# The routing's row buffers inside the output weight's home, with two tiles read ahead

## The chip, the cores and the metric

The kernel runs on one core of one Trainium2 chip. The metric is device microseconds of the whole program, lowest being best. A core has a matmul engine (PE, with its weight load PEld), a vector engine (DVE), a scalar engine (ACT), GpSimd (POOL) and a sync engine (SP). SP computes nothing: it waits on semaphores and issues DMAs, one after the other, from one queue of instructions. All engines run their own instruction stream and meet only at semaphores.

## The reference

One decoder layer over 2048 tokens of width 1024: a mixer (gated linear attention and retention), then a mixture of experts.

```python
h = rmsnorm(x, norm1) * (1.0 + sc1) + sh1
x = x + g1 * hybrid_mixer(h, positions, w_in, w_gk2, b_gk, gla_onorm, ret_onorm, w_out)
h = rmsnorm(x, norm2) * (1.0 + sc2) + sh2
x = x + g2 * moe_ffn(h, w_router, b_router, w_gu, b_gu, w_down, b_down)   # top 4 of 32 experts
return rmsnorm(x, norm_f)
```

`hybrid_mixer` ends with `o @ w_out`, where `o` has shape (2048, 1024). `moe_ffn` picks four experts per token by `h @ w_router + b_router`, weighs them by a softmax, and adds up the four experts' results.

## The kernel before, in words

The 2048 tokens are 16 tiles of 128 rows. The program has three phases, with a barrier of all engines between them.

- The entry phase multiplies by `w_in` and writes the result to memory (up to about 753 us).
- The mixer phase walks the 16 tiles. In each tile DVE makes `o_out` (L1200, `output`), SP stores it to the memory tensor `mixed` (L972, `store`), and one sixteenth of `w_out` is scaled and split into a high and a low part: POOL scales (L1029), ACT makes the high part (L1130), DVE the low part (L1253, `out_weights_lo`, counted by `w_lo_done`). The unsplit weight lies in the tile `raw`, whose second half holds the rows 512 to 1023 of `w_out`; the split parts lie in `split`. After the last tile SP waits until the stores have landed (L1000), and the barrier follows.
- The token phase starts with the routing, again over 16 tiles. PE multiplies the rows of `mixed` with the split weight (transposes L1745, products L119 to L121 into the bank `acc`). DVE adds the rows of `x` (`residual`, L1584, two halves a tile, counted by `x2`), ACT and DVE make the norm and `h2` (L1518 to L1523, L1629, L1631), PE multiplies by the router weight (L1781), DVE picks the four best and their places, POOL writes these to memory (L1489). DVE also makes the first rows of the result (`first_rows`, L1591, into one of two buffers `yi`), which SP stores (L1455, `store_y`). Then the experts run, group after group, from 1220 us to 3935 us, with weights that SP streams into `raw` in eight pieces of 512 KB.

In a trace a tile that shares memory with another is shown under one name: `rou_yi` is `yi` or `bd`, `rou_x` is `x`, `x2` or `g2`, and `rou_h` is `h2` or `norm2`.

What orders the work around the change is written out by hand. On SP, at the start of the routing, stand in this order: two loads of `o` (L1433), nine setup loads (router weight, biases, modulation rows, `norm2`; L1441 to L1447), two loads of `x` (L1437), then the loop over the tiles (`load_o` waits for the transposes that read the buffer, `load_x` for `x2`, `store_y` for `yi`). After the loop come the eight pieces of the first expert's weight (L1468), and then the stores of `yi` for the last four tiles, 12 to 15. On DVE the last tile's step is: `residual(15, 1)`, `first_rows(14)`, `h2` of tile 15, the list of places of tile 14, the router's choice of tile 15. `first_rows(14)` waits until the store of tile 12 has left its buffer (`y_out`, L1589 to L1591).

Of the kernel before, what the change touches and what calls it, by code (L numbers as in the profile page):

```python
# [19 lines left out]
P = 128  # L20
# [7 lines left out]
D = 1024  # L28
S = 2048
NT = S // P  # L30
# [93 lines left out]
def for_tiles(eng, step):  # L124


    for u in range(2):
        step(u, u, 0)
    with eng.Fori(1, NT // 2 - 1) as j:
        for u in range(2):  # L130
            step(j * 2 + u, u, j)
    for u in range(2):
        step(NT - 2 + u, u, NT // 2 - 1)
# [735 lines left out]
def phase_mixer(nc, k, A, keep):  # L869
# [63 lines left out]
    with nc.Block() as block:  # L933

        @block.sync
        def _(sp):
# [59 lines left out]

            for_tiles(sp, step)
            store(NT - 1, 1)
            for u in range(2):
# [367 lines left out]
def routing_programs(nc, k, A, keep):  # L1367
# [22 lines left out]
    sh2, A2 = (k.sb(n, [P, D]) for n in ("sh2", "A2"))  # L1390
    o, x = k.sb("o", [P, 2, D]), k.sb("x", [P, 2, D])
    ohi, olo = (k.sb(n, [P, 2, KD, P], F32R) for n in ("o_hi", "o_lo"))
# [27 lines left out]
    keep["table_t"] = table_t  # L1420
    o_in = [k.sem(f"o_in{s}") for s in range(2)]
    x_in = [k.sem(f"x_in{s}") for s in range(2)]
    o_t = keep["o"].rearrange("(t p) n -> p t n", p=P)
# [5 lines left out]
    def sync(sp):  # L1429

        def load_o(i, u):
            sp.wait_ge(ev["t1"], i + 1)
            sp.dma_start(o[:, u], o_t[:, bass.ds(i + 1, 1)]).then_inc(o_in[u], 16)  # L1433
# [4 lines left out]

        for u in range(2):
            load_o(u, u)  # L1440
        sp.dma_start(wr[:], A["w_router"].rearrange("o (s p) e -> p (o s) e", p=P)).then_inc(setup_dma, 16)  # L1441
# [5 lines left out]
        sp.dma_start(norm2[:], row(A["norm2"])).then_inc(setup_dma, 16)  # L1447
        for u in range(2):
            load_x(u, u)

        def store_y(t, u):
# [14 lines left out]

        for n in range(RAW):
            sp.dma_start(raw[:, n], expert_piece(A, 0, n)).then_inc(first_in, 16)  # L1468
        for t in range(NT - 4, NT):
            store_y(t, t % 2)  # L1470
# [25 lines left out]
    def scalar(act):  # L1496
# [3 lines left out]
        def first_weights_hi(n):  # L1500
            act.wait_ge(first_in, RAW * 16)
            nc.scalar.copy(first[:, 0, n * SK:(n + 1) * SK], raw[:, n]).then_inc(first_hi, 1)
# [45 lines left out]
        for_tiles(act, step)  # L1548
        act.wait_ge(h2_out, 16 * (NT + 1))
        act.sem_inc(rows_left, 1)  # L1550

# [1001 lines left out]
def program(nc, A, out):  # L2553
# [4 lines left out]
    with ExitStack() as ctx:  # L2558
# [18 lines left out]
        with ExitStack() as mixing:  # L2577
# [18 lines left out]
            keep["raw"] = kw.sb("raw", [P, 2, KD, N])  # L2596
            keep["split"] = kw.sb("split", [P, 4, KD, N], F32R)
            run(phase_mixer)

# [22 lines left out]
```

## Time and profile before

| what | value |
|---|---|
| three runs | 3978.67, 3974.34, 3974.16 us, median 3974.34 |
| the profiled execution | 3978.82 us, its span 3976.8 us |
| granted PE clock, mean | 0.981 of full speed |
| PE busy | 3791.2 us, 95% of the span |
| DVE busy | 2500.3 us, 63% |
| last store of the mixer, issue | 917.24 us |
| first instruction of the routing | 921.10 us |
| last tile's `residual` | 1175.62 us |
| first matmul work of the experts | 1220.49 us |

PE is busy for nearly all of the span, so the page's shares say little about a change of a few microseconds. Two stretches have PE idle: from 911.65 to 925.08 us around the barrier between mixer and routing, and between 1176 and 1220 us, where the last tile's routing has to end before the first expert can begin. These are read instruction by instruction.

### The profile page before, as it was taken

To read this page: it belongs to the slowest core of one execution; us is meant where nothing else is said; L and a number is where in the kernel's file an instruction comes from. 1 tells how busy PE (TensorE), PEld (TensorE's weight loads), DVE (VectorE), ACT (ScalarE), POOL (GpSimd) and SP (SyncE) were. 2 spreads that over 40 slices of the span, in tenths; PEclk is the share of its full clock that TensorE was granted. 3 is DMA by queue.
4 is the path that set the end of the run, shared out by engine and by line. 5 is a ranking of instruction groups with operands and counts; after the bars stand their busy time and mean duration, and the time that the engine had idled before them with its cause. 6 is when DMAs were issued, how large, how long until landed. Compare 5 with 4: busy or idle time off the path is not lost.

```text
span 3976.8 us, 67030 instructions
## 1 busy us (share of the span) xinstructions
PE 3791.2 (95%) x17917; PEld 3113.0 (78%) x17918; DVE 2500.3 (63%) x3917; ACT 1614.8 (41%) x2355; POOL 657.3 (17%) x712
## 2 busy tenths in 40 slices
PE   8999999898997999999999999999999999999995
PEld 5888788787876778878877878878888878888774
DVE  5363343696776786576577678587656565756764
ACT  3222321573223454354355454364334344433443
POOL 0110110111221211111111212122111102211301
PEclk9999999899998999999999999999999999999997
DMA  6342441664345797587588788597577566666755
GB/s 250 137 147 87 152 145 67 228 229 149 139 148 169 225 349 224 157 280 232 148 285 296 226 276 265 169 313 256 177 211 223 174 225 196 229 180 189 226 189 193
DMA packets 373240, 811.29 MB, mean 204 GB/s; under 512 B 31435, under 2 KB 31620, under 8 KB 368149
## 3 DMA queue, kind: packets, MB, share of 16 engines
q1 hardware_dynamic: 318210, 659.75, 48.1%
q0 software_dynamic: 49744, 133.33, 13.6%
q10 hardware_dynamic: 5220, 17.36, 1.1%
q8 instruction: 37, 0.61, 0.1%
q14 instruction: 29, 0.24, 0.0%
HBM read 704.36 MB, written 105.97 MB: 204 GB/s over the span
## 4 chain that ended last, share of the span: by engine, by line
PE 58%; DVE 8%; issue 5%; DMA 2%; DVEq 2%; ACT 1%; SPq 0%; POOL 0%; POOLq 0%; ACTq 0%
PE tok_bank_acc L119 15%; PE tok_bank_acc L121 15%; PE tok_bank_acc L120 15%; DVE weights_split L2173 2%; PE tok_bank_acc L2423 2%; PE tok_bank_acc L2424 2%; DVE weights_first L2173 2%; PE tok_bank_ta L2351 1%; PE rou_bank_acc L119 1%; PE rou_bank_acc L121 1%; PE rou_bank_acc L120 1%; PE tok_bank_tx L2343 1%; DMA weights_raw<-in_w_gu 1%; PE rou_bank_sm L1781 1%; DVE tok_a_lo L2270 1%
## 5 line engine op out<-in xcount | busy, mean ns | idle before, releaser
L2073 ACT CAST weights_split<-weights_raw 128x1024 fp32r<-128x1024 f32 x468 | 477.3, 1057 | 398.0 <-PE tok_bank_acc L121 271.3
L2173 DVE TENSOR_TENSOR weights_split<-weights_raw,weights_split 128x1024 fp32r<-128x1024 f32 x468 | 545.6, 1218 | 29.2 <-ACT weights_first L2073 13.9
L2173 DVE TENSOR_TENSOR weights_first<-weights_raw,weights_first 128x1024 fp32r<-128x1024 f32 x464 | 538.0, 1217 | 8.3 <-ACT weights_first L2073 8.2
L2073 ACT CAST weights_first<-weights_raw 128x1024 fp32r<-128x1024 f32 x464 | 472.7, 1051 | 141.6 <-PE tok_bank_acc L121 91.5
L2053 POOL DMA_INDIRECT y_rows<-tok_act_row,tok_token x110 | 205.8, 1871 | 1957.3 <-DVE tok_act_row L2289 1922.3
L119 PE MATMUL tok_bank_acc<-weights_first,weights_split 128*128 128x512 f32 x1120 | 448.2, 400 | 8.9 <-DVE weights_first L2173 6.4
L119 PE MATMUL tok_bank_acc<-weights_split 128*128 128x512 f32 x1120 | 439.2, 392 | 2.8 <-DVE weights_split L2173 1.6
L121 PE MATMUL tok_bank_acc<-weights_first,weights_split 128*128 128x512 f32 x1120 | 438.0, 391 | 0.0
L120 PE MATMUL tok_bank_acc<-weights_first,weights_split 128*128 128x512 f32 x1120 | 437.0, 390 | 0.0
L121 PE MATMUL tok_bank_acc<-weights_split 128*128 128x512 f32 x1120 | 436.2, 389 | 0.0
L120 PE MATMUL tok_bank_acc<-weights_split 128*128 128x512 f32 x1120 | 435.9, 389 | 0.0
L119 PE MATMUL ent_bank_acc<-ent_w_hi,ent_h_hi 128*128 128x512 f32 x896 | 356.5, 398 | 1.4 <-DVE ent_w_lo L610 1.2
L120 PE MATMUL ent_bank_acc<-ent_w_lo,ent_h_hi 128*128 128x512 f32 x896 | 351.4, 392 | 0.0
L121 PE MATMUL ent_bank_acc<-ent_w_hi,ent_h_lo 128*128 128x512 f32 x896 | 351.1, 392 | 0.0
L2097 ACT CAST tok_a_hi<-tok_bank_ta 128x512 fp32r<-128x512 f32 (+1 forms) x158 | 88.8, 562 | 452.9 <-PE tok_bank_ta L2351 452.9
L2079 ACT CAST weights_split<-tok_bank_tx 128x512 fp32r<-128x512 f32 (+1 forms) x158 | 81.2, 566 | 431.3 <-PE tok_bank_tx L2343 431.3
L119 PEld LDWEIGHTS tok_bank_acc<-weights_first,weights_split 128*128 128x128 f32 x1120 | 211.0, 188 | 53.5 <-issue 11.1
L119 PEld LDWEIGHTS tok_bank_acc<-weights_split 128*128 128x128 f32 x1120 | 210.3, 188 | 49.8 <-issue 5.6
L119 PE MATMUL tok_bank_acc<-weights_first,tok_a_hi 128*128 128x512 f32 x560 | 229.1, 409 | 20.3 <-DVE tok_a_lo L2270 12.9
L121 PEld LDWEIGHTS tok_bank_acc<-weights_first,weights_split 128*128 128x128 f32 x1120 | 210.8, 188 | 45.0
L121 PEld LDWEIGHTS tok_bank_acc<-weights_split 128*128 128x128 f32 x1120 | 210.2, 188 | 44.4
L120 PEld LDWEIGHTS tok_bank_acc<-weights_split 128*128 128x128 f32 x1120 | 210.4, 188 | 42.6
(393 smaller groups left out, 6982.9 us busy)
## 6 DMA issues: line engine op xcount, KB each, us to landing
weights_raw<-in_w_gu SPq DMA_DIRECT2D x624, 512.0 KB, 6.8
weights_raw<-in_w_down SPq DMA_DIRECT2D x312, 512.0 KB, 7.2
tok_bias<-in_b_gu SPq DMA_DIRECT2D x39, 1024.0 KB, 4.7
proj<-ent_stage SPq DMA_DIRECT2D x112, 256.0 KB, 2.0
early_w_raw<-in_w_in POOLq DMA_DIRECT2D x12, 2048.0 KB, 11.0
ent_w_ada<-in_w_ada POOLq DMA_DIRECT2D x64, 256.0 KB, 3.5
mix_late<-proj SPq DMA_DIRECT2D x48, 256.0 KB, 3.6
mod_w_ada<-in_w_ada SPq DMA_DIRECT2D x8, 1024.0 KB, 13.4
```

The lines of the kernel that those rows point to most:

```text
L119: nc.tensor.matmul(out, act_hi, w_hi, start=first, stop=False)
L120: nc.tensor.matmul(out, act_hi, w_lo, start=False, stop=False)
L121: return nc.tensor.matmul(out, act_lo, w_hi, start=False, stop=last)
L1781: mm = nc.tensor.matmul(sm[:, 0:E], h2T[:, s], wr[:, s], start=(s == 0), stop=(s == KD - 1))
L2053: pool.indirect_dma_start(out=keep["y"][c - NGU], out_offset=bass.IndirectOffsetOnAxis(ap=token[0:rows, t:t + 1], axis=0), in_=weighted_at ...
L2073: nc.scalar.copy(whi[c % 2][:, j * SK:(j + 1) * SK], raw[:, n % RAW]).then_inc(hi_done, 1)
L2079: nc.scalar.copy(xhi[:, t, 4 * b:4 * b + 4, 0:n], tx[:, b, :, 0:n]).then_inc(xhi_done, 1)
L2097: nc.scalar.copy(ahi[:, t, 4 * q:4 * q + 4, 0:n], ta[:, :, 0:n]).then_inc(ahi_done, 1)
L2173: nc.vector.tensor_tensor(wlo[c % 2][:, rows], raw[:, n % RAW], whi[c % 2][:, rows], ALU.subtract).then_inc(lo_done, 1)
L2270: nc.vector.tensor_tensor(out, ta[:, :, 0:n], ahi[:, t, s, 0:n], ALU.subtract).then_inc(alo_done, 1)
L2423: nc.tensor.matmul(out, a_hi[:, t, s], w_hi, start=(s == 0), stop=False)
L2424: mm = nc.tensor.matmul(out, a_hi[:, t, s], w_lo, start=False, stop=(s == KD - 1))
```

## The change

The buffers `o` and `x` of the routing (two tiles of 512 KB each) are no longer memory of their own. They lie in the second half of `raw`, which holds the unsplit `w_out` until the mixer has split it. The first two tiles of both are read at the end of the mixer phase, as soon as the sixteenth piece of the weight is split. In exchange the pieces of the first expert's weight that belong in that half (pieces 4 to 7) can be read only when the routing has used its last rows: SP waits for the last transposes (`t1`) and the last `residual` (`x2`) before it issues them. That wait stands in SP's order ahead of the stores of the tiles 12 to 15. The scalar engine's split of the first pieces waits for four loads instead of eight, and it waits for the later four before it reports that the routing is over.

```diff
@@ mixer, sync engine, behind the loop over the tiles
+            sp.wait_ge(w_lo_done, NT)
+            for u in range(2):
+                sp.dma_start(keep["o_rows"][:, u], o_t[:, u + 1]).then_inc(keep["o_in"][u], 16)
+                sp.dma_start(keep["x_rows"][:, u], tiles_of(A["x"])[:, u:u + 1]).then_inc(keep["x_in"][u], 16)
             store(NT - 1, 1)
@@ routing_programs
-    o, x = k.sb("o", [P, 2, D]), k.sb("x", [P, 2, D])
+    o, x = keep["o_rows"], keep["x_rows"]
@@ routing, sync engine
-        for u in range(2):
-            load_o(u, u)
...
-        for u in range(2):
-            load_x(u, u)
-
@@ routing, sync engine, behind the loop over the tiles
-        for n in range(RAW):
+        for n in range(PIECES):
             sp.dma_start(raw[:, n], expert_piece(A, 0, n)).then_inc(first_in, 16)
+        sp.wait_ge(ev["t1"], NT + 2)
+        sp.wait_ge(ev["x2"], NT + 2)
+        for n in range(PIECES, RAW):
+            sp.dma_start(raw[:, n], expert_piece(A, 0, n)).then_inc(later_in, 16)
         for t in range(NT - 4, NT):
             store_y(t, t % 2)
@@ routing, scalar engine
-            act.wait_ge(first_in, RAW * 16)
+            act.wait_ge(first_in, PIECES * 16)
...
         act.wait_ge(h2_out, 16 * (NT + 1))
+        act.wait_ge(later_in, (RAW - PIECES) * 16)
@@ program
+            room = keep["raw"][:, 1].rearrange("p s n -> p (s n)").rearrange("p (b u d) -> p b u d", b=2, u=2)
+            keep["x_rows"], keep["o_rows"] = room[:, 0], room[:, 1]
+            keep["o_in"], keep["x_in"] = ([kw.sem(f"{n}_in{u}") for u in range(2)] for n in "ox")
```

The sync engine's order at the end of the mixer and the start of the routing (`mixed` is the memory tensor of the mixer's rows, `weights_raw` is `raw`, L972 is the store of a tile):

```order
 L967 DMA mix_late<-proj 128x512
-L972 DMA mixed<-mix_o_out 128x1024 x2
+L972 DMA mixed<-mix_o_out 128x1024
+L1000 DMA weights_raw<-mixed 128x1024
+L1001 DMA weights_raw<-in_x 128x1024
+L1000 DMA weights_raw<-mixed 128x1024
+L1001 DMA weights_raw<-in_x 128x1024
+L972 DMA mixed<-mix_o_out 128x1024
 L933 UNCONDITIONAL_BRANCH
-L2524 UNCONDITIONAL_BRANCH
-L1433 DMA rou_o<-mixed 128x1024 x2
```

Four loads now stand between the stores of the tiles 14 and 15, and the two loads of `o` at the routing's start are gone.

The same engine behind the routing's loop (`in_w_gu` is the expert weight, L1455 the store of half a tile of `yi`):

```order
 L1461 COMPARE_AND_BRANCH
-L1468 DMA weights_raw<-in_w_gu 128x2x512 x8
+L1468 DMA weights_raw<-in_w_gu 128x2x512 x4
+L1472 DMA weights_raw<-in_w_gu 128x2x512 x4
 L1455 DMA y_rows<-rou_yi 128x512 x8
```

The eight pieces are four and four, with the wait of L1469 and L1470 of the change between them, and the eight half stores of the tiles 12 to 15 come behind both as before.

## Rows read from the trace of the kernel before

**Rows 1.** The page's first part: busy time, share of the span, instructions.
```profile
PE 3791.2 (95%) x17917; PEld 3113.0 (78%) x17918; DVE 2500.3 (63%) x3917; ACT 1614.8 (41%) x2355; POOL 657.3 (17%) x712
```

**Rows 2.** Chain of waits, 890 to 975 us: start us, us, what.
```profile
926.82 11.45 DMA rou_h<-in_norm
...
941.99 0.70 DVE rou_x L1584
942.83 0.47 PE rou_bank_acc L119
```

**Rows 3.** Timeline of PE, 923 to 943 us: start, us, line, operation, [idle before].
```profile
925.08 1.97 PE L1745 MATMUL rou_bank_tp<-keep_const,rou_o 128*128 128x128 f32 x8 [13.44 <-DMA rou_o<-mixed]
...
942.15 0.39 PE L121 MATMUL rou_bank_acc<-weights_split,rou_o_lo 128*128 128x512 f32 x1
```

**Rows 4.** Timeline of SP's queue, 900 to 960 us.
```profile
908.96 8.63 SPq L972 DMA_DIRECT2D mixed<-mix_o_out  x2
921.29 0.82 SPq L1433 DMA_DIRECT2D rou_o<-mixed  x2
922.16 0.43 SPq L1441 DMA_DIRECT2D rou_w_router<-in_w_router  x1
...
926.82 0.73 SPq L1447 DMA_DIRECT2D rou_h<-in_norm  x1
```

**Rows 5.** Timeline of DVE and POOL at the end of the mixer, 895 to 960 us.
```profile
913.65 1.41 DVE L1253 SCALAR_TENSOR_TENSOR weights_split<-weights_raw,mix_o_norm,weights_split 128x512 fp32r<-128x512 f32 x2
...
914.97 2.19 DVE L1200 SCALAR_TENSOR_TENSOR mix_o_out<-mix_oc,mix_r,mix_late 128x128 f32<-128x128 f32 x8
921.10 0.12 POOL L1476 MEMSET rou_run<- 128x32 f32 x1 [21.62 <-POOLq L94]
```

**Rows 6.** DMA issues, 908 to 960 us: KB each, median us to landing.
```profile
mixed<-mix_o_out SPq DMA_DIRECT2D x2, 512.0 KB, 2.6
```

**Rows 7.** Stretches at the barrier: us, busy by engine, PEclk, DMA share, GB/s.
```profile
910.00:911.00 1.00, 1.00 (x8) 0.92 (x7) 0.20 (x1) 1.00 (x4) 0.00 (x0) 1.00 0.99 406
...
922.00:926.00 4.00, 0.92 (x5) 0.92 (x6) 0.88 (x3) 0.45 (x1) 0.58 (x1) 0.50 0.90 279
926.00:928.00 2.00, 1.05 (x5) 0.65 (x4) 0.29 (x1) 0.91 (x2) 0.00 (x0) 0.50 0.64 113
928.00:938.00 10.00, 8.95 (x37) 7.39 (x38) 2.28 (x4) 1.24 (x3) 0.00 (x0) 0.79 1.02 343
```

**Rows 8.** Chain of waits, 1115 to 1240 us.
```profile
1175.62 0.70 DVE rou_x L1584
...
1178.09 1.30 DVE rou_h L1629
...
1198.78 2.11 DMA places<-rou_rec,rou_idx
...
1220.49 1.97 PE tok_bank_tx L2343 x8
```

**Rows 9.** Timeline of DVE in the last tile.
```profile
1176.23 1.21 DVE L1591 TENSOR_TENSOR rou_yi<-rou_bank_tq,rou_x 128x1024 f32<-128x1024 f32 x1
```

**Rows 10.** Timeline of SP's queue, 1120 to 1290 us.
```profile
1146.10 0.35 SPq L1437 DMA_DIRECT2D rou_x<-in_x  x1
...
1148.36 7.61 SPq L1468 DMA_DIRECT2D weights_raw<-in_w_gu  x8
1156.09 40.14 SPq L1455 DMA_DIRECT2D y_rows<-rou_yi  x8
...
1272.34 4.15 SPq L1966 DMA_DIRECT2D weights_raw<-in_w_gu  x4
```

**Rows 11.** L1455, the stores of `yi`, 1145 to 1200 us.
```profile
DMA to landing us min/median/max: 2.5/6.1/10.1
```

**Rows 12.** L1468, durations of seven of the eight issues, ns.
```profile
L1468 SPq DMA_DIRECT2D weights_raw<-in_w_gu x7: 402/567/892, 1148.4 to 1152.3; - x7
```

**Rows 13.** Stretches with expert weights on their way: columns as in rows 7.
```profile
1151.00:1155.00 4.00, 4.00 (x27) 3.37 (x26) 2.86 (x12) 1.08 (x2) 0.00 (x0) 1.00 0.99 275
1155.00:1165.00 10.00, 10.00 (x53) 8.50 (x53) 7.10 (x29) 2.25 (x6) 3.90 (x4) 1.00 1.05 398
...
1273.00:1281.00 8.00, 8.00 (x39) 6.64 (x38) 4.64 (x7) 1.51 (x2) 0.00 (x0) 1.00 0.81 257
```

**Rows 14.** Who SP waited for, 1140 to 1203 us: us, times, longest.
```profile
SPq L1943 <- POOLq L1494: 2.9, 1, 2.9
```

More of the change, by code:

```diff
@@ L1420, in routing_programs @@
     keep["table_t"] = table_t
-    o_in = [k.sem(f"o_in{s}") for s in range(2)]
-    x_in = [k.sem(f"x_in{s}") for s in range(2)]
+    o_in, x_in = keep["o_in"], keep["x_in"]
+    later_in = k.sem("later_in")
+    k.signals += o_in + x_in
     o_t = keep["o"].rearrange("(t p) n -> p t n", p=P)
```

## The prediction, made before the changed kernel was run

> **What bounds the kernel now.** The page's first part comes first: PE is busy for 95% of the span and the other engines are far below [rows 1]. So a change that touches only DMAs and buffers can win or lose time only where PE stands still and waits for something else. The chain of waits shows where that is near this change. There are two places.
>
> The first is the barrier between mixer and routing. PE's first transposes come after 13.44 us of idle time, released by the first load of `o` [rows 3]. The chain, though, doesn't run through that load: it runs through the last of the nine setup loads, `norm2`, issued at 926.82 and landed 11.45 us later at about 938.3, and then through DVE's setup to the first `residual` at 941.99 and PE at 942.83 [rows 2]. PE itself got to the end of tile 0's second product only at about 942.5 (its last matmul starts at 942.15 and takes 0.39) [rows 3], and the second half of that `residual` needs it. So two chains end there within a microsecond: PE's, which begins with `o`, and the setup's, which begins with SP.
>
> The second is the routing's last tile. From the last `residual` at 1175.62 through `h2` at 1178.09, the places in memory at 1198.78 and the gathered rows to PE at 1220.49, the chain has nothing beside it [rows 8]. A microsecond that is lost there is lost for the whole program, since the experts start behind it and PE is full from there on.
>
> **The change at the barrier.** SP may read the first rows when the last part of the weight is split. The last two L1253 are done at 913.65 + 1.41 = 915.06 [rows 5]. SP is free then: it has issued tile 14's store at 908.96 and waits for `o_out` of tile 15, which DVE gives at 914.97 + 2.19 = 917.16 [rows 4, 5]. Four issues at the 0.41 us of the old `o` loads (0.82 for two) end at about 916.8 [rows 4], so tile 15's store is still issued at about 917.2, as before. The issue costs nothing.
>
> The transfer does. The store now has four loads of 0.52 MB (2.1 MB) ahead of it in the same queue. That such a queue is worked off in order shows in `norm2`: 11.45 us from issue to landing, with the loads before it unfinished [rows 2], against 2.6 us for the same 512 KB on an idle queue [rows 6]. A whole microsecond of the store of tile 14 runs at 406 GB/s [rows 7]; the start of a burst is slower (279 GB/s over 922 to 926, where `o` is read) [rows 7]. I let the loads' data begin at 916.0, move 0.45 MB in the first two microseconds and the rest at 410: 918 + 1.65/0.41 = 922.0. The store's 0.52 MB adds 1.4 us and its end 0.2, so it lands at 923.6. Before, it landed at 908.96 + 8.63 - 0.35 + 2.6 = 919.8, counting 0.35 for the last issue [rows 4, 6]. The barrier and the routing's first instruction, 921.10 before [rows 5], come 3.75 us later, at 924.85. Bounds: nothing, if the store overtakes the loads, and 5.2 us, if the whole 2.1 MB goes at 343 to 406 GB/s behind a start as slow as the worst row.
>
> What comes back: PE finds `o` in place and starts its transposes about 0.2 us after the routing's start, at 925.05, against 925.08 before [rows 3]. The 3.98 us between the routing's start and PE's are gone, and the barrier is later by the same amount. From there PE's chain is unchanged, so tile 0's product ends near 942.5 again. The setup chain: its first issue comes 0.2 us after the start, at 925.05, where it was at 922.16 behind the two `o` issues, so 2.9 us later, and `norm2` is issued at 926.82 + 2.9 = 929.7 [rows 4]. It has the 1.05 MB of `o` no longer ahead of it: 3.1 us at 343 GB/s, the rate from 928 to 938 [rows 7]. That alone puts its landing at 938.3 + 2.9 - 3.1 = 938.1; without the `x` loads beside it, up to 3 us more, at 935.2. Since PE ends at 942.5 anyway, an earlier landing brings nothing. Net at the barrier: 0.0 us, bounds -3.7 (store not held up, setup earlier too) and +1.7.
>
> **The change at the routing's end.** Pieces 0 to 3 go where they did. SP then stands at `x2` of tile 15, that is until 1175.62 + 0.70 = 1176.3 [rows 8]. It reacts at once: the load of `x` behind a `residual` was issued at 1146.10 [rows 10], within 0.1 us of it. Behind the wait on SP stand pieces 4 to 7 and the stores of the tiles 12 to 15. Who needs those stores: `first_rows(14)` on DVE writes the buffer of tile 12. Before, that store was issued at 1156.09 and landed 10.1 us later, at 1166.2 [rows 10, 11], long ahead of `first_rows(14)` at 1176.23 [rows 9]. Now the store is ready by then and isn't even issued. And DVE's next instruction behind `first_rows(14)` is `h2` of tile 15, on the chain.
>
> The sum, from 1176.35: the four issues take 4 x 0.567 = 2.3 us [rows 12] and the data starts about 1.0 us after the first (issued 1272.34 in the experts, the transfer visible from 1273.3 on) [rows 10, 13]. The 2.1 MB of expert weight don't go at 406: from 1151 to 1155 the rate is 275 GB/s at a DMA share of 0.99, then 398 [rows 13], and the four pieces of 1273 to 1281 took the eight microseconds at 257, with gaps at a share of 0.81 [rows 13]. I take 7.0 us (300 GB/s), so the pieces end at 1184.35. The store of tile 12 is 0.52 MB behind them, 1.4 us and 0.3 for its end: 1186.1. `first_rows(14)` then runs 1.21 [rows 9] to 1187.4, and `h2` starts there instead of at 1178.09 [rows 8]: +9.3 us. Everything behind is one chain and moves with it. Bounds: at 398 GB/s from the first byte the pieces take 5.3 us and the delay is 7.6; at 257 throughout and with the issues slow it is 11. If the store could pass the pieces, it would be issued by 1178.8 and land at the earliest 2.5 us later [rows 11], for +4.4. All of these are losses: nothing in this stretch gets shorter, as SP doesn't report the end of the routing late either (its report was 2.9 us ahead of POOL's [rows 14], and both move).
>
> The earlier wait for four instead of eight pieces on ACT wins nothing: the eight were there before. The wait for the later pieces is over at about 1184.4, twenty microseconds before the routing's end. Moving `o` and `x` to other addresses changes no instruction's size.
>
> A rule speaks on the size. The Trainium skill, *DMA: Bandwidth & Descriptors*, section "Anatomy of one DMA", puts a DMA at about 2.0 us plus its bytes by 436 GB/s (fitted to GpSimd's path). As an estimate by that page, the 2.62 MB of pieces and store would need 8.0 us and the delay would be 7.2. The rows with expert weights are slower than that, 275 GB/s with the engines at 0.99 [rows 13], so I keep them.
>
> **The sum.** 0.0 + 9.3 = +9.3 us on the profiled execution's 3978.82 us gives 3988.1. That execution was the slowest of the four shown; against the median of 3974.34 the same sum gives 3983.6, and that is what I give.
>
> **The rivals.** What this kernel's measurement can tell from no change is taken as 0.2%, 7.9 us.
>
> - (A) The forecast: the store of tile 12 waits behind four pieces, barrier even. +9.3, own range +8 to +13. Chance 0.58.
> - (B) As A, but the pieces run as fast as the `x` and `o` loads, at 398 GB/s from the start, or the barrier gives a little back. End +7.6, barrier 0 to -3: about +6, 3980.3, not slower by 0.2%. For it: 398 GB/s holds for ten microseconds in rows 13, with weights in them. Against it: both bursts of weights begin slow. Chance 0.26.
> - (C) Not slower by one mechanism: requests in a queue overlap so far that a store behind loads isn't held. Then the barrier gives -3.7 and the end costs +4.4, together +0.7: 3975.0. It decides from the point where the store of tile 15 lands within 3 us of its issue. Against it stands the 11.45 us of `norm2` and the 10.1 us of tile 12's store behind the eight pieces [rows 2, 11]. Chance 0.10, with the wait at the end hidden in some other way included.
> - (D) The barrier costs too: a late store (+5.2) and the setup chain ending behind PE's, +2 to +4, with the end at +9.3 or more: about +12.5, 3986.8. For it: DMAs are full between 928 and 938. Chance 0.06.
>
> Chance of slower by over 0.2%: A and D without A's low edge, 0.62. Within 0.2%: 0.36. Faster by over 0.2% would need 7.9 us, and no row has more than 3.7 us to give: 0.02. The range from 3976.5 to 3989.0 takes in B, most of D, half of C, and the 4.5 us between the runs of one kernel.
>
> **What would show it.** Right: in the changed profile DVE's L1591 before the last `h2` is some 10 us late and its idle time is released by a DMA, the store of `yi`; `first_rows(14)` starts 9 to 10 us behind the last `residual`; PE's first work of the experts is 45 + 9 us behind that `residual` instead of 44.9. At the barrier the last store of the mixer takes 6 to 7 us to land, and PE's first transposes start within 0.5 us of 925.1. Wrong: the store of tile 15 landing in 3 us, or PE's first transposes before 923, or the last `h2` less than 5 us behind `residual`.

## The result, and the profile after

| kernel | median us | lowest to highest | runs | ratio to before, 95% interval |
|---|---|---|---|---|
| before (same chip) | 3976.93 | 3974.16 to 3979.27 | 7 | |
| changed | 3990.95 | 3987.32 to 3993.21 | 7 | 1.0033 [1.0024, 1.0042] |

The change makes the kernel slower by 0.33%, some 13 us (the medians lie 14.0 us apart). The direction was forecast. The size wasn't: 3990.95 us lies above the 3983.6 us predicted and above the top of the range, 3989.0. The profiled execution took 3993.11 us against 3978.82 before, 14.3 more; the spans differ by 14.4 (3991.2 against 3976.8).

The page's first part again says nothing on where it went; PE does the same work with the same share [rows 1]:

```profile
PE 3793.8 (95%) x17917; PEld 3115.5 (78%) x17918; DVE 2500.6 (63%) x3917; ACT 1611.9 (40%) x2355; POOL 671.0 (17%) x712
```

**The barrier.** Single executions drift by a microsecond and more before they reach this place. So I count every time at the barrier from M, the end of the last two `out_weights_lo` on DVE: 915.06 us before [rows 5], 916.01 after (914.60 + 1.41 below; DVE's timeline, start us, us, line, operation, idle before).

```profile
914.60 1.41 DVE L1257 SCALAR_TENSOR_TENSOR weights_split<-weights_raw,mix_o_norm,weights_split 128x512 fp32r<-128x512 f32 x2
915.92 2.18 DVE L1204 SCALAR_TENSOR_TENSOR mix_o_out<-mix_oc,mix_r,mix_late 128x128 f32<-128x128 f32 x8
927.53 0.91 DVE L1559 MEMSET rou_yi<- 128x1024 int32 x1 [9.42 <-PEq L94]
```

SP's queue after answers to [rows 4]:

```profile
916.03 0.33 SPq L1000 DMA_DIRECT2D weights_raw<-mixed  x1
916.41 0.43 SPq L1001 DMA_DIRECT2D weights_raw<-in_x  x1
...
918.19 0.44 SPq L972 DMA_DIRECT2D mixed<-mix_o_out  x1
927.24 0.39 SPq L1444 DMA_DIRECT2D rou_w_router<-in_w_router  x1
...
931.11 0.63 SPq L1450 DMA_DIRECT2D rou_h<-in_norm  x1
```

The four loads start 0.02 us after M and hide behind `o_out`: the store is issued at M + 2.18, as before. What it costs is its landing. DMA issues from 913 to 930 us, the last number the microseconds from issue to landing, against 2.6 in [rows 6]:

```profile
mixed<-mix_o_out SPq DMA_DIRECT2D x1, 512.0 KB, 7.8
```

The stretches while it is under way (the columns of [rows 7]: engines, granted PE clock, DMA share, GB/s):

```profile
919.00:920.00 1.00, 0.00 (x0) 0.00 (x0) 0.00 (x0) 0.00 (x0) 0.00 (x0) 0.50 1.08 422
...
921.00:922.00 1.00, 0.00 (x0) 0.00 (x0) 0.00 (x0) 0.00 (x0) 0.00 (x0) 0.50 0.90 217
922.00:923.00 1.00, 0.00 (x0) 0.00 (x0) 0.00 (x0) 0.00 (x0) 0.00 (x0) 0.50 0.68 221
923.00:924.00 1.00, 0.00 (x0) 0.00 (x0) 0.00 (x0) 0.00 (x0) 0.00 (x0) 0.50 0.99 401
```

The burst doesn't stay at 410 GB/s: two whole microseconds in its middle run at half of that. The chain of waits and PE's timeline behind it answer to [rows 2, 3]:

```profile
931.11 10.70 DMA rou_h<-in_norm
...
945.53 0.70 DVE rou_x L1589
946.37 0.47 PE rou_bank_acc L119
```

```profile
927.71 1.94 PE L1750 MATMUL rou_bank_tp<-keep_const,weights_raw 128*128 128x128 f32 x8 [15.11 <-POOLq L1482]
...
945.59 0.39 PE L121 MATMUL rou_bank_acc<-weights_split,rou_o_lo 128*128 128x512 f32 x1
```

PE's first transposes are no longer released by a load but by the barrier itself. They come at M + 11.70 (before: + 10.02), the first `residual` at M + 29.52 (before: + 26.93). What sets the first `residual` is the setup chain, as before: `norm2` is issued at M + 15.10 and lands at M + 25.80 (before: + 11.76 and + 23.21). PE goes on behind the `residual`, at M + 30.36 (before: + 27.77). The barrier is 2.6 us late for good.

**The routing's end.** The chain of waits answers to [rows 8]:

```profile
1179.14 0.70 DVE rou_x L1589
1179.91 0.37 SPq L1472
...
1181.93 0.68 SPq L1455
1182.65 7.38 DMA y_rows<-rou_yi
...
1191.26 1.29 DVE rou_h L1634
...
1211.93 2.11 DMA places<-rou_rec,rou_idx
...
1234.30 1.96 PE tok_bank_tx L2348 x8
```

and DVE's timeline to [rows 9]:

```profile
1190.12 1.23 DVE L1596 TENSOR_TENSOR rou_yi<-rou_bank_tq,rou_x 128x1024 f32<-128x1024 f32 x1 [10.29 <-DMA y_rows<-rou_yi]
```

`first_rows(14)` stood idle for 10.29 us and was released by the store of tile 12, which SP issued at 1181.93 where it had been issued at 1156.09 [rows 10]. `h2` of the last tile comes 12.12 us behind the last `residual` (before: 2.47), so this stretch is longer by 9.65 us.

The experts' transposes at 1220.49 [rows 8] and 1234.30 are not the first ones. PE's timeline has an earlier group of eight at 1208.30 before and at 1221.65 after, for rows gathered first; the chain runs through the later group, and the times below count to that one.

The whole difference of the two spans, in the order of the program:

| part | us |
|---|---|
| up to M (915.06, 916.01) | +0.95 |
| M to the last `residual` (260.56, 263.13) | +2.57 |
| last `residual` to `h2` (2.47, 12.12) | +9.65 |
| `h2` to PE's work of the experts on the chain (42.40, 43.04) | +0.64 |
| from there to the end (2756.3, 2756.9) | +0.6 |
| sum | +14.4 |

The second and third part are the change's. Of the others, 41.8 to 43.0 and 2754.9 to 2760.1 are what all the later kernels show, too, with no order in it, and M lies between 908.3 and 916.0: they are the spread of single executions.

### The profile page after: what moved, and what is told of

Same layout as the page of the kernel before. It is cut to its first block, busy times and chain, and to the rows that moved or that the text cites. A ratio compares the mean times of both kernels' runs of the same rounds, so it can differ in the third digit from the quotient of the medians.

```text
span 3991.2 us, 67031 instructions
## 1 busy us (share of the span) xinstructions
PE 3793.8 (95%) x17917; PEld 3115.5 (78%) x17918; DVE 2500.6 (63%) x3917; ACT 1611.9 (40%) x2355; POOL 671.0 (17%) x712
## 4 chain that ended last, share of the span: by engine, by line
PE 58%; DVE 8%; issue 5%; DMA 3%; DVEq 2%; ACT 1%; SPq 0%; POOL 0%; POOLq 0%; ACTq 0%
PE tok_bank_acc L119 15%; PE tok_bank_acc L121 15%; PE tok_bank_acc L120 15%; DVE weights_split L2178 2%; PE tok_bank_acc L2428 2%; PE tok_bank_acc L2429 2%; DVE weights_first L2178 1%; PE rou_bank_acc L119 1%; PE rou_bank_acc L121 1%; PE tok_bank_ta L2356 1%; PE rou_bank_acc L120 1%; DMA weights_raw<-in_w_down 1%; PE tok_bank_tx L2348 1%; PE rou_bank_sm L1786 1%; DMA weights_raw<-in_w_gu 1%
## 5 line engine op out<-in xcount | busy, mean ns | idle before, releaser
L2058 POOL DMA_INDIRECT y_rows<-tok_act_row,tok_token x110 | 216.0, 1964 | 1952.3 <-DVE tok_act_row L2294 1917.3
```

The source lines that it names most:

```text
L2058: pool.indirect_dma_start(out=keep["y"][c - NGU], out_offset=bass.IndirectOffsetOnAxis(ap=token[0:rows, t:t + 1], axis=0), in_=weighted_at ...
```

## The experiments

The first four were timed with before on one chip: before 3977.34 us median (3973.72 to 3982.22, 28 runs). Undone were the two halves of the cost, each alone and both together.

**e1_stores_first: the stores of tiles 12 and 13 ahead of the wait.**

```diff
+        for t in range(NT - 4, NT - 2):
+            store_y(t, t % 2)
         sp.wait_ge(ev["t1"], NT + 2)
         sp.wait_ge(ev["x2"], NT + 2)
         for n in range(PIECES, RAW):
             sp.dma_start(raw[:, n], expert_piece(A, 0, n)).then_inc(later_in, 16)
-        for t in range(NT - 4, NT):
+        for t in range(NT - 2, NT):
             store_y(t, t % 2)
```

> The changed kernel, with the stores of yi of tiles 12 and 13 issued ahead of the wait for the last residual, so that pieces 4 to 7 of the expert weight stand behind them. Theory Q (the order of SP's queue is the cost at the routing's end): first_rows(14) starts 0.6 us behind the last residual again instead of 11.0, h2 of tile 15 starts 2.5 us behind it instead of 12.1, and the kernel is 9.6 us faster than the changed one: about 3 us over the kernel before (the barrier's part stays: last store of the mixer lands 7.8 us after its issue, first residual 2.6 us late against the mixer's end). Rival R (the 2.1 MB of pieces at the end cost by themselves, by delaying whatever DMA of the tail they meet): h2 still comes in 2.5 us, but the way from h2 to PE's first work of the experts grows from 42.4 us by 2 us or more, and the kernel stays 5 us or more over the kernel before.

Measured: 3981.23 us (3978.54 to 3984.19, 10 runs), ratio 1.001 [1.0, 1.0019]. Its chain of waits at the end:

```profile
1174.68 0.70 DVE rou_x L1591
...
1177.15 1.29 DVE rou_h L1636
```

`h2` comes 2.47 us behind the last `residual`, to the hundredth as in the kernel before. The four pieces still stand behind the same wait, and cost nothing. So the loss at the end is wholly the order of two stores behind four loads; it is worth 3990.95 - 3981.23 = 9.7 us of median (10.1 if each is counted from the kernel before that was timed beside it), and the trace said 9.65. At the barrier nothing changed: first `residual` at M + 29.23.

**e2_rows_in_routing: the row loads back at the routing's start, the end as in the changed kernel.**

```diff
@@ mixer, sync engine
-            sp.wait_ge(w_lo_done, NT)
-            for u in range(2):
-                sp.dma_start(keep["o_rows"][:, u], ...)
-                sp.dma_start(keep["x_rows"][:, u], ...)
@@ routing, sync engine: load_o(u, u) ahead of the setup loads, load_x(u, u) behind them
```

> The changed kernel with the four row loads put back to their old places in the routing (o ahead of the setup loads, x behind them); buffers still in raw, pieces 4 to 7 late, stores behind them. Theory Q: the barrier is as before (mixer's last store lands 2.6 us after issue, first residual at the mixer's end + 27.4 us), the end costs 9.6 us at h2, so +9.6 to +10.5 over the kernel before. If the cost at the barrier came from the buffers' new place (DMAs into raw) and not from the order of the queue, the first residual would still be about 2.6 us late, and the sum +12 or more.

Measured: 3989.36 us (3984.77 to 3990.05, 7 runs), ratio 1.0027 [1.0015, 1.0038]. DVE starts the routing at M + 6.36 and PE at M + 10.34, both as before; `residual` comes at M + 26.48, a little ahead of before. `h2` is 12.59 us behind the last `residual`. The loss is 3989.36 - 3977.34 = 12.0 us, more than the 9.6 to 10.5 expected and as large as the rival's 12. In the trace 10.1 of it is the end. The first `residual` isn't 2.6 us late, as the rival wanted, but the last one is 1.1 us late (M + 261.69 against + 260.56). That lies in PE's product: the second half's `residual` waits for PE and comes at M + 29.19, against about + 27.5 before, and PE's clock is back at full level only 9.8 us after its first transposes, against 7 before. Whether the buffers' new place has a part in that, no run separates; e4, with the same buffers, has no loss that can be measured.

**e3_rows_behind_store: the row loads behind the mixer's last store, the end as in the changed kernel.**

```diff
             sp.wait_ge(w_lo_done, NT)
+            store(NT - 1, 1)
             for u in range(2):
                 sp.dma_start(keep["o_rows"][:, u], ...)
                 sp.dma_start(keep["x_rows"][:, u], ...)
-            store(NT - 1, 1)
```

> The changed kernel with the four row loads behind the mixer's last store instead of ahead of it. Theory Q: the store lands 2.6 us after its issue again, the routing starts 5.2 us earlier than in the changed kernel; PE starts when the first o has landed, about 1 to 2 us after the routing's start. The setup loads stand behind 2.1 MB. First residual at the mixer's end + 24 to 28 us (before 27.4, changed 29.9); the end costs 9.6 us as in the changed kernel; in all +6 to +10 over the kernel before. Rival S (what is late at the barrier is PE's clock and the setup loads, not the store): the first residual stays 29 to 30 us behind the mixer's end although the store lands early.

Measured: 3986.23 us (3982.74 to 3990.07, 10 runs), ratio 1.0023 [1.0013, 1.0033]. The store lands 3.0 us after its issue instead of 7.8, DVE starts at M + 6.69. PE's timeline:

```profile
921.45 1.97 PE L1750 MATMUL rou_bank_tp<-keep_const,weights_raw 128*128 128x128 f32 x8 [10.38 <-DMA weights_raw<-mixed]
```

That is M + 6.96, 3.1 us earlier than before. The first `residual` comes at M + 26.52, though, only 0.4 us earlier: it waits for the setup chain, whose `norm2` takes 12.2 us to land here. PE then stands still for 1.61 us ahead of its next product. The setup chain takes most of what reading the rows early gains.

**e4_both: e1 and e3 together.**

> Both: stores of tiles 12 and 13 ahead of the wait, row loads behind the mixer's last store. Theory Q: nothing is left of the loss; first residual 0 to 3.5 us earlier than in the kernel before, h2 of the last tile 2.5 us behind the last residual. Ratio to the kernel before 0.999 to 1.0002. Under R or S 2 to 5 us slower than the kernel before.

Measured: 3978.03 us (3974.58 to 3981.35, 10 runs), ratio 1.0002 [0.9992, 1.0011]: not to be told from before. `residual` at M + 25.67, last one at M + 259.39, `h2` 2.46 us behind it. With both orders mended, the moved buffers and the late pieces cost nothing that can be measured, and the early rows bring nothing that can.

Next: is it the amount of data ahead of the store that counts, and is it SP's queue or the DMA engines that all queues share? Of each of these four there is one run, beside one of before at 3973.11 us; they are read by their traces.

**f1_o_rows_only: half of the amount ahead of the store.**

```diff
                 sp.dma_start(keep["o_rows"][:, u], ...)
-                sp.dma_start(keep["x_rows"][:, u], ...)
@@ routing, sync engine, behind norm2
+        for u in range(2):
+            load_x(u, u)
@@ and the stores of tiles 12 and 13 as in e1
```

> Edit: of the four row loads ahead of the last mixer store only the two of `o` stay (1.05 MB instead of 2.10 MB); the two of `x` are issued in the routing, behind the loads of norm2; stores of tiles 12 and 13 go ahead of the wait at the routing's end, so that the end is as before. Times count from the end of the last out_weights_lo. Theory Q (the store lands behind what lies ahead of it in SP's queue, so its landing grows with that amount): landing about 5.2 us after its issue (2.6 without rows, 7.8 with all four), routing's DVE starts at about +9.0 and PE with it at about +9.2 to +10.1, first residual between +26.5 and +29.3, near +27.5; time about 3979. Rival S (any row load ahead of the store costs the full amount, for instance by a fixed price of a second kind of transfer): landing 7 us or more, DVE start +11.4, first residual +29.2. Rival R (only the setup rows that run behind the routing's start count, the store's delay is free): first residual +26.5 with DVE start late.

**f2_more_rows_ahead: 3.67 MB ahead of the store instead of 2.10.** It adds two loads of rows that nothing uses.

```diff
+            for n in ("rt", "gT", "kup"):
+                sp.wait_ge(ev[n], NT + 2)
+            sp.dma_start(early[:, 0], proj_t[:, 0:1, 0:3 * N]).then_inc(extra_in, 16)
+            sp.dma_start(early[:, 1], proj_t[:, 1:2, 0:3 * N]).then_inc(extra_in, 16)
             store(NT - 1, 1)
+            sp.wait_ge(extra_in, 32)
@@ and the stores of tiles 12 and 13 as in e1
```

> Edit: two further loads of 0.79 MB each, of rows that nothing uses, stand between the four row loads and the last mixer store (3.67 MB ahead of the store instead of 2.10 MB); stores of tiles 12 and 13 go ahead of the wait at the routing's end. Theory Q (landing of the store is the queue ahead of it): landing 11.5 to 12.5 us after its issue, the routing's DVE and PE both start at about +15 to +16.5 after the last out_weights_lo, first residual at about +33 (3.9 us later than with the four row loads alone), time about 3985. Rival P (the delay is hidden once PE's start is no longer the first thing late, or the burst reaches full rate, so the cost levels off): first residual at +30.5 or less.

**f3_rows_on_act_queue: the same four loads at the same time from another queue.**

```diff
@@ mixer, sync engine
-            sp.wait_ge(w_lo_done, NT)
-            ... the four loads
@@ mixer, scalar engine, behind its last step
+            act.wait_ge(w_lo_done, NT)
+            for u in range(2):
+                act.dma_start(keep["o_rows"][:, u], ...)
+                act.dma_start(keep["x_rows"][:, u], ...)
@@ and the stores of tiles 12 and 13 as in e1
```

> Edit: the four row loads keep their time of issue but are issued by ACT, whose queue carries nothing else then, and no longer by SP ahead of the last mixer store; stores of tiles 12 and 13 go ahead of the wait at the routing's end. Theory Q in its strict form (the store waits for its turn in SP's queue): with a queue of its own it lands 2.6 to 5 us after its issue, the routing starts at +7 to +9, first residual near +27. Rival B (the 16 DMA engines are shared and 2.1 MB more is under way, whatever the queue): landing at 7 to 8 us as with the loads in SP's queue, routing's start +11.4, first residual +29.2. Between them: engines that take the queues in turn would let the store through at about half the backlog.

The landing of the last mixer store is the last number of its row among the DMA issues of 913 to 930 us. f1 has the first row, f2 the second, f3 the third:

```profile
mixed<-mix_o_out SPq DMA_DIRECT2D x1, 512.0 KB, 3.9
```

```profile
mixed<-mix_o_out SPq DMA_DIRECT2D x1, 512.0 KB, 11.5
```

```profile
mixed<-mix_o_out SPq DMA_DIRECT2D x1, 512.0 KB, 7.7
```

| kernel | MB of loads ahead | landing us | DVE starts, M + | first `residual`, M + | last, M + |
|---|---|---|---|---|---|
| before | 0 | 2.6 | 6.32 | 26.93 | 260.56 |
| f1 | 1.05 | 3.9 | 7.62 | 25.43 | 258.83 |
| changed | 2.10 | 7.8 | 11.52 | 29.52 | 263.13 |
| e1 | 2.10 | 7.8 | 11.45 | 29.23 | 262.70 |
| f3 | 2.10, ACT's queue | 7.7 | 11.36 | 29.02 | 262.48 |
| f2 | 3.67 | 11.5 | 16.26 | 35.12 | 268.77 |

f1 took 3973.48 us and f3 3978.76. f2 took 3985.56 us, as Q had it (3985), and its landing of 11.5 is the low end of the 11.5 to 12.5 expected. The cost doesn't level off: from 2.10 to 3.67 MB the landing grows by 3.7 us for 1.57 MB, or 424 GB/s (the store is also issued 1.0 us later, so by M it lands 4.7 us later). The first `residual` is later by more, 5.9 us against e1: 1.0 from the store's own issue (M + 3.22, behind two more issues), 3.7 from the landing, 1.1 from a slower setup.

f1 was off: landing expected at 5.2 us, measured 3.9, and a first `residual` at M + 26.5 to 29.3, measured + 25.43. I had spread the 5.2 us of the four loads evenly. But in f1 the store is issued 1.4 us after the last load's issue ended, 0.4 us in the changed kernel, and 1.05 MB is mostly through by then. The cost isn't proportional. What seems to count is how much is still under way when the store is issued; no run varied that gap alone.

f3 decides against the strict form of Q. Its own rows, of ACT's queue and of SP's:

```profile
913.89 0.35 ACTq L1143 DMA_DIRECT2D weights_raw<-mixed  x1
...
915.24 0.45 ACTq L1144 DMA_DIRECT2D weights_raw<-in_x  x1
```

```profile
916.05 0.34 SPq L972 DMA_DIRECT2D mixed<-mix_o_out  x1
924.93 0.40 SPq L1444 DMA_DIRECT2D rou_w_router<-in_w_router  x1
```

The store has SP's queue for itself and still takes 7.7 us. DVE starts at M + 11.36 and the first `residual` comes at + 29.02, as rival B had them (11.4, 29.2). So the wait isn't for a turn in SP's queue. Queues served in turn would have let the store through behind about half of the backlog; in this one trace it lands as late as behind all of it, whichever queue issued the loads. This also corrects the prediction, which took the delay for the order of a single queue.

**f4_two_pieces_then_store: the same question at the routing's end.**

```diff
         sp.wait_ge(ev["x2"], NT + 2)
-        for n in range(PIECES, RAW):
+        for n in range(PIECES, PIECES + 2):
             sp.dma_start(raw[:, n], expert_piece(A, 0, n)).then_inc(later_in, 16)
+        store_y(NT - 4, 0)
+        for n in range(PIECES + 2, RAW):
+            sp.dma_start(raw[:, n], expert_piece(A, 0, n)).then_inc(later_in, 16)
-        for t in range(NT - 4, NT):
+        for t in range(NT - 3, NT):
             store_y(t, t % 2)
```

> Edit of the changed kernel at the routing's end only: of the four weight pieces behind the wait, two go, then the store of tile 12, then the other two, then the stores of tiles 13 to 15. Everything at the mixer's end stays as in the changed kernel (first residual +29.2 after the last out_weights_lo). Theory Q (first_rows(14) waits for store 12's landing behind the pieces ahead of it): half the pieces, so first_rows(14) and h2(15) come 6 to 7.5 us behind the last residual instead of 12.1, and the first tokens' chain moves by the same; time about 3984 to 3986. Rival T (the wait is for the issue of stores 12 and 13 or for a full queue, not for the bytes ahead): h2(15) stays at 12 us, time 3990. Rival W (the wait costs nothing in the end because the expert weights bound the tokens' start): h2(15) early, first expert work where it is in the changed kernel.

Measured: 3985.78 us, inside the 3984 to 3986 expected, though its `h2` is not where Q had it. Chain of waits:

```profile
1176.60 0.70 DVE rou_x L1592
1177.37 0.37 SPq L1472
...
1178.36 0.40 SPq L1455
1178.80 6.36 DMA y_rows<-rou_yi
...
1186.38 1.29 DVE rou_h L1637
```

`h2` comes 9.78 us behind the last `residual`: earlier than the 12.12 of four pieces, so rival T (no effect of the bytes) falls, but far from the 6 to 7.5 that I expected. Half the bytes take away only 2.3 of the 9.65 us. The stretches show where the time went:

```profile
1179.00:1180.00 1.00, 0.00 (x0) 0.00 (x0) 0.00 (x0) 1.00 (x3) 0.00 (x0) 0.82 1.02 213
1180.00:1181.00 1.00, 0.00 (x0) 0.00 (x0) 0.00 (x0) 0.91 (x1) 0.00 (x0) 0.50 0.86 125
1181.00:1182.00 1.00, 0.00 (x0) 0.00 (x0) 0.00 (x0) 0.00 (x0) 0.00 (x0) 0.50 0.95 271
```

The burst begins slowly, with 0.6 MB in these three microseconds, and a store issued into that start seems to pay for it whether two or four pieces are ahead. The two pieces issued behind the store may hold it up as well; f4 can't tell the one from the other. At the barrier, 2.1 MB issued right behind a store added 0.4 us to its landing (e3, 3.0 against 2.6).

Last: is there a version that wins? e4 left PE waiting for the setup chain, and both e3 and e4 have PE at half clock for its first ten microseconds. These four were timed together, before at 3976.76 us (3972.05 to 3982.29, 33 runs).

**g1_residual_before_setup: e4, and DVE does the first `residual` ahead of the setup.**

```diff
@@ DVE
-        setup()
+        residual(0, 0, 0, 1)
+        setup()
@@ PE: the wait for the setup moves down to tile 0's router product
-        pe.wait_ge(setup_dma, 9 * 16)
-        pe.wait_ge(bd_lo, 1)
+            if is_tile(i, 0):
+                pe.wait_ge(setup_dma, 9 * 16)
+                pe.wait_ge(bd_lo, 1)
@@ and on ACT the copy into bd3 comes behind the first tile's norm
```

> Edit on top of the version with the row loads behind the last mixer store and stores 12 and 13 ahead of the wait: VectorE does the first tile's two residuals before the routing's setup, ScalarE's copy of the third table behind its first tile, TensorE's wait for the setup moves from ahead of tile 0's second part to its router product. Theory S (in that version the first residual at +25.7 after the last out_weights_lo waits for the setup chain and TensorE's first product ends at about +25.4): TensorE resumes about 1.1 us earlier, at about +25.4 instead of +26.5 (before: +27.8), time 1 to 2.4 us under the kernel before, if nothing later is bound by the setup. Rival C (TensorE's own clock, which stays at half speed until some 9 us after its start, is the bound): the same, since the product ends no earlier; gain within 0.5 us. Rival L (the setup, done later, holds the first tile's router product or its bias): TensorE's idle time only moves and the time is as before or up to 3 us more.

Measured: 3975.19 us (3974.03 to 3979.98, 11 runs), ratio 1.0 [0.9991, 1.0009]. DVE's timeline:

```profile
932.57 0.69 DVE L1592 TENSOR_TENSOR rou_x<-rou_bank_acc,weights_raw 128x512 f32<-128x512 f32 x1 [2.21 <-PE rou_bank_acc L121]
938.01 0.69 DVE L1592 TENSOR_TENSOR rou_x<-rou_bank_acc,weights_raw 128x512 f32<-128x512 f32 x1 [4.75 <-PE rou_bank_acc L121]
```

The first half's `residual` comes at M + 18.83 and the second half's at M + 24.27 (M is 913.74 here). It waits for PE now, not for the setup, and PE no longer waits for it. The last `residual` is at M + 257.97, 2.6 us ahead of before and 1.4 ahead of e4. Theory S has its order of events, but not all of this lead is its own. PE's first work is the same in e4 and g1 and starts at M + 6.96 and + 6.87, yet its clock is at full level again 9.8 us after that start in e4 and 6.9 us after it in g1 (e4, then g1; engines, granted clock third from the right):

```profile
931.00:931.50 0.50, 0.50 (x3) 0.45 (x2) 0.50 (x2) 0.04 (x1) 0.00 (x0) 0.81 1.04 410
926.00:928.00 2.00, 2.00 (x10) 1.60 (x9) 0.00 (x0) 0.00 (x0) 0.00 (x0) 0.63 1.00 376
```

Tile 0's product ends 18.81 us after the start in e4 and 17.37 us in g1. These 1.4 us come with the clock; the wait that the new order takes away is the 0.74 us that PE stands still in e4. The median is 1.6 us lower than that of before, which the interval doesn't tell from nothing.

**g2_residual_first_warm_pe and g3_warm_pe_only: 78 further transposes at the mixer's end, with and without g1's order.**

```diff
             for_tiles(pe, step)
+            for _ in range(78):
+                nc.tensor.transpose(b_gT[:, 0:P], ident, ident)
```

> Edit: the previous one, and TensorE does 78 further 128x128 transposes of a constant at the mixer's end, so that it is busy while it now waits for the routing's rows. Theory S with the clock: with the clock at its full level when the first transposes begin, TensorE's transposes and its first product take about 3 us less (the half of the 7 to 10 us it spends at half clock before the product's end), so that the first residual comes at about +22 to +23 if the setup no longer bounds it; time 4 to 6 us under the kernel before. Rival L: the setup chain is then the bound at tile 0's router product, so only 1 to 2 us are won. Rival D (the extra transposes run past the arrival of the rows and delay the start): up to 2 us later than the kernel before it.

> Edit: row loads behind the last mixer store, stores 12 and 13 ahead of the wait at the routing's end, and the 78 further transposes at the mixer's end, but the setup ahead of the first residual as in the kernel before. Theory S (the setup chain bounds the first residual at +25.7): TensorE's first product ends 3 us earlier but waits; gain 0 to 0.7 us. Rival C (TensorE's clock bounds it): 3 us less than the kernel before.

Measured: g2 3974.56 us (3973.34 to 3981.36, 11 runs), ratio 0.9996 [0.9987, 1.0005]; g3 3977.04 us (3972.93 to 3979.36, 11 runs), ratio 1.0 [0.9991, 1.0009]. The stretches of g2 at the barrier, the granted clock in the third column from the right:

```profile
920.00:922.00 2.00, 0.78 (x8) 0.55 (x5) 1.59 (x4) 1.68 (x3) 0.21 (x1) 1.00 0.98 367
922.00:924.00 2.00, 1.22 (x3) 0.98 (x4) 0.72 (x2) 0.00 (x0) 0.37 (x1) 0.75 1.18 340
924.00:926.00 2.00, 2.00 (x8) 1.56 (x7) 0.00 (x0) 0.00 (x0) 0.00 (x0) 0.50 1.02 213
926.00:928.00 2.00, 2.00 (x12) 1.78 (x11) 0.44 (x1) 1.06 (x2) 0.00 (x0) 0.89 1.04 367
```

The clock is at its full level when PE begins (its eight transposes take 1.07 us instead of 1.94). Then PE waits 2.0 us for the split of the first rows, until 922.78, and behind that wait, at about 923, the clock falls to half and stays there until about 926. So of the 3 us expected only 0.6 are seen: the first half's `residual` is at M + 18.28 against M + 18.83 in g1, the last one at M + 257.19. The median is 2.2 us under before where 4 to 6 were expected, and the interval doesn't tell it from nothing. In g3 the setup chain bounds the first `residual` at M + 25.34, PE stands still for the stretch below, and its clock falls again:

```profile
932.00:934.00 2.00, 0.00 (x0) 0.00 (x0) 1.88 (x3) 0.24 (x1) 0.00 (x0) 1.00 0.00 0
...
936.00:938.00 2.00, 2.00 (x11) 1.80 (x9) 1.28 (x1) 0.60 (x4) 0.00 (x0) 0.50 0.93 281
```

Its last `residual` is at M + 260.66, as before. A PE that is early at a place that the setup bounds wins nothing.

**f1_again_timed: f1 with its interval.**

> The kernel with only the two loads of `o` in the mixer ahead of the last store, timed. Its trace had the first residual at +25.4 after the last out_weights_lo and the last one at +258.8, where the kernel before has +26.9 and +260.6. Theory Q (the store lands 2.6 us later, VectorE's setup starts 1.3 us later and TensorE 2.2 us earlier, the setup's own rows land faster as half the rows are through): 1.5 to 2 us under the kernel before, ratio 0.9996, inside what can be told from no change. Rival N (that lead was noise of one run): equal to the version with no rows ahead, ratio 1.0 to 1.0005.

Measured: 3976.24 us (3973.25 to 3981.34, 11 runs), ratio 1.0002 [0.9993, 1.0011]. The trace repeats: `residual` at M + 25.81, the last one at M + 259.32, 1.2 us ahead of before. The lead shows in both traces of f1, against the one of before, and is too small for the runs: Q and N aren't told apart. No version beats the kernel before by more than can be measured.

## Why the prediction was wrong in size

**The end was right.** The step "four pieces, then the store of tile 12, then `first_rows(14)`, then `h2`" happened in that order, with the releaser that was named. The sum gave +9.3 us and 9.65 was measured; e1 took exactly this away. Inside it the parts stood thus: from the first issue to the store's landing 9.75 predicted, 10.1 measured (1179.91 to 1182.65 + 7.38).

The estimate that the prediction made by the Trainium skill, *DMA: Bandwidth & Descriptors*, section "Anatomy of one DMA", was 8.0 us for these bytes and 7.2 for the delay (worked out again, 8.0 us gives 7.5). The trace doesn't agree: 10.1 and 9.65.

The rows with weights were the better guide. This burst, too, starts slowly, at 209 and 223 GB/s:

```profile
1181.00:1182.00 1.00, 0.00 (x0) 0.00 (x0) 0.00 (x0) 0.94 (x4) 0.00 (x0) 1.00 0.87 209
1182.00:1183.00 1.00, 0.00 (x0) 0.00 (x0) 0.00 (x0) 1.00 (x2) 0.00 (x0) 0.63 0.86 223
```

**The step that failed is "Net at the barrier: 0.0 us, bounds -3.7 and +1.7".** It measured +2.6, outside its bounds. Three terms of it were mis-sized, all in the same direction.

- The store's landing: 6.4 us predicted, 7.8 measured, so the barrier is later by 5.2 us, not 3.75. I had let the burst run at 410 GB/s after its start; it fell to 217 and 221 for two microseconds. With the upper bound of 5.2 that the text has, PE's start comes out 1.4 us late, inside the +1.7 (measured 1.7); what the net lacks is in the next two terms.
- PE's chain: "unchanged from there on". From its first transposes to the end of tile 0's product it took 17.46 us before (925.08 to 942.15 + 0.39 [rows 3]) and 18.27 after (927.71 to 945.59 + 0.39). PE starts 1.7 us later by M and is 0.8 us slower: the end of the product moves by 2.5 us. The 0.8 us go with the clock, which is back at full level 7 us after the start before and 8.8 us after it in the changed kernel (before, then after):

```profile
932.00:933.00 1.00, 1.00 (x9) 1.00 (x9) 0.00 (x0) 0.00 (x0) 0.00 (x0) 0.95 1.11 393
936.00:937.00 1.00, 1.00 (x6) 0.81 (x5) 0.07 (x1) 0.68 (x2) 0.00 (x0) 0.75 1.04 422
```

The same holds over the other traces: 17.4 us with the clock back after 6.9 (g1), 18.2 after 8.5 (e1), 18.8 after 9.8 (e4), half a microsecond of product for each microsecond at half clock. Why it comes back sooner or later isn't known, and of the kernel before there is one trace.
- The setup chain, which sets the first `residual`: I had `norm2` issued 2.9 us later and landing 0.2 us earlier than before, because I took 3.1 us off for the 1.05 MB of `o` that was no longer ahead. By M it was issued 3.3 us later and landed 10.70 us after its issue instead of 11.45 [rows 2], only 0.75 shorter. So it landed 2.6 us late, and that is the 2.6 us of the barrier. In e2, with `o` ahead as before, it took 10.8, in the kernels with the rows early 10.2 to 12.2. So the bytes of `o` didn't set it. What sets it isn't settled; over 921 to 950 us about half of the packets are short ones, which fits the setup's rows being slow by themselves, and no run separated that:

```profile
DMA packets 2711, 5.56 MB, mean 192 GB/s; under 512 B 1392, under 2 KB 1392, under 8 KB 2710
```

So the bytes ahead were priced too high where they were thought to come back, and too low where they held the store. With these, rival D (the barrier costs too, a late store and the setup chain behind PE's, about +12.5) was the right one, at 0.06; its 2 to 4 us at the barrier hold the 2.6 and its sum is near the 13 to 14 measured. I gave it so little because I added the mean of each term and saw them cancel, instead of asking whether two chains that already ended within a microsecond of each other could both absorb 5 us.

The rest of the miss is the base: the median of three runs, 3974.34, was a low draw. The later medians of the same kernel are 3976.93, 3977.34 and 3976.76, so about 2.6 us of the 7.35 between predicted and measured have nothing to do with the change. The barrier's 2.6 and the end's 0.35 leave 1.8 us, which is less than the spread of single executions (3987.32 to 3993.21).

**What was right otherwise:** the issues of the loads cost nothing (store issued at M + 2.18, as before), `o` was in place when PE started, e4, which keeps ACT's earlier wait, isn't faster than before, and C (the store overtakes) fell, as 7.8 us of landing against its limit of 3 shows. Of the signs that were named, those of the end came: `first_rows(14)` starts 10.98 us behind the last `residual` (9 to 10 expected), released by the store, and the experts' work on the chain 55.2 us behind it (54). Those of the barrier didn't: the store took 7.8 us instead of 6 to 7, and PE's first transposes came at 927.71, not within 0.5 us of 925.1.

## What to carry to other kernels

A load that is put ahead of a barrier doesn't cost its issue, but the landing of every store that the barrier waits for: put the store first (3.0 us instead of 7.8 here), and don't count on another queue (7.7 us in f3). Before a wait is put into SP's order, look at each DMA behind it and ask who needs its buffer back; here two stores behind the wait cost three quarters of the whole loss, and moving them up took it away. Where two chains end within a microsecond of each other, a gain on one alone is worth little (in e3 PE starts 3.1 us earlier and the first `residual` comes 0.4 us earlier), and a delay ahead of both is paid except for what each of them gets back by itself (here 2.6 of 5.2 us). So work out both chains to their ends with the delay in them.

## What the runs showed of the hardware that was not expected

- In one trace (f3) a store on a queue of its own took 7.7 us behind 2.1 MB issued from another queue, the same as behind them in its own queue (7.8), and 3.0 us ahead of them (e3).
- A burst of row loads isn't even: 422 and 344 GB/s, then 217 and 221, then 401 again in single microseconds, with no other engine at work. The dip returns in other kernels with the four loads ahead of the store (229 and 242 in e1, 254 and 213 in f4). Why it dips wasn't found.
- PE's clock returned to full level a different time after PE's first transposes, though PE did the same work: 6.9 us after them in g1, 7 before, 8.8 in the changed kernel, 9.8 in e2 and e4. With PE busy up to the barrier (g2) the clock stayed at full level through a wait of 1.8 us ahead of the first transposes, and fell behind the next wait, of 2.0 us.
